# The first token tile's expert choice by halves of four heads, and query products ahead of later modulation

**Profile.** One profiled execution on the slowest core, in us unless ns is written; L12 is line 12 of the kernel. 1 busy time (PEld: TensorE's weight loads), 2 busy tenths in 40 slices (PEclk: granted clock), 3 DMA queues, 4 the chain that ended last, 5 costly groups with the idle time before them and its releaser, 6 DMA issues. The chain is left out here.

```text
span 4879.9 us, 35987 instructions
## 1 busy us (share of the span) xinstructions
PE 2503.0 (51%) x11521; PEld 1161.8 (24%) x11521; DVE 2715.7 (56%) x6317; ACT 534.9 (11%) x1129; POOL 2691.7 (55%) x2676
## 2 busy tenths in 40 slices
PE   7986788523323343343347775688802322333344
PEld 3435555201000000010014532365600000000001
DVE  2128657876676656666554400475798677655420
ACT  1017541000000000000000000354100000000000
POOL 1102300567677776776777774140176777777775
PEclk9988999766556556566569988799956666555568
DMA  6510021899999999999999998101299999999998
GB/s 206 181 50 13 17 93 43 341 355 408 406 391 398 407 404 396 408 404 396 408 393 397 403 405 335 58 20 70 86 409 387 409 407 378 401 408 408 409 394 358
DMA packets 472535, 1495.98 MB, mean 307 GB/s; under 512 B 59506, under 2 KB 116550, under 8 KB 468766
## 3 DMA queue, kind: packets, MB, share of 16 engines
q0 software_dynamic: 368640, 1342.34, 69.7%
q1 hardware_dynamic: 71112, 101.97, 6.1%
q10 hardware_dynamic: 32598, 49.39, 3.0%
HBM read 1477.38 MB, written 16.14 MB: 306 GB/s over the span
## 5 line engine op out<-in xcount | busy, mean ns | idle before, releaser
L1585 POOL DMA_INDIRECT experts_U<-in_peer_u_dram,experts_expert x1280 | 1236.8, 966 | 900.6 <-DVE experts_expert L1380 489.0
L1995 PE MATMUL experts_acc<-experts_V,experts_lent 128*32 128x512 f32 x4480 | 896.9, 942 | 1471.5 <-DMA experts_V<-in_peer_v_dram,experts_turned 1470.3
L2171 DVE CUSTOM_DVE_ANT_0 experts_U<-experts_U,experts_acc 128x1024 f32<-128x1024 f32 x952 | 1155.6, 1220 | 744.6 <-DMA experts_U<-in_peer_u_dram,experts_expert 736.0
L1604 POOL DMA_INDIRECT experts_V<-in_peer_v_dram,experts_turned x1120 | 1129.5, 1008 | 492.6 <-issue 312.4
L1995 PEld LDWEIGHTS experts_acc<-experts_V,experts_lent 128*32 128x32 f32 x4480 | 179.0, 147 | 2095.7 <-issue 2093.4
L2171 DVE CUSTOM_DVE_ANT_0 experts_U<-experts_U,Y 128x1024 f32<-128x1024 f32 x328 | 401.6, 1225 | 384.9 <-DMA experts_U<-in_peer_u_dram,experts_expert 384.2
L429 PE MATMUL proj_acc<-W,HT 128*128 128x512 f32 (+2 forms) x832 | 319.7, 543 | 4.2 <-DMA W<-in_w_in_dram 2.7
L2116 DVE TENSOR_TENSOR experts_lent<-experts_acc,experts_G 128x1024 f32<-128x1024 f32 x10 | 12.2, 1222 | 359.3 <-PE experts_acc L1995 359.3
L429 PEld LDWEIGHTS proj_acc<-W,HT 128*128 128x128 f32 x832 | 157.1, 191 | 166.0 <-issue 138.6
L1931 PE MATMUL experts_keys<-experts_QT,Y 128*128 128x240 f32 (+1 forms) x832 | 186.1, 383 | 11.4 <-DMA experts_QT<-in_w_in_dram 10.3
L514 DVE COPY PR<-proj_acc 128x512 f32<-128x512 f32 (+2 forms) x52 | 32.3, 624 | 278.4 <-PE proj_acc L429 278.4
(11 more groups left out here) (288 smaller groups left out, 3478.7 us busy)
## 6 DMA issues: line engine op xcount, KB each, us to landing
experts_YT<-in_ada_w_dram SPq DMA_DIRECT2D x24, 1024.0 KB, 16.5
experts_U<-in_peer_u_dram,experts_expert POOLq DMA_INDIRECT x1280, 8.8
W<-in_w_in_dram SPq DMA_DIRECT2D x9, 2048.0 KB, 10.4
experts_V<-in_peer_v_dram,experts_turned POOLq DMA_INDIRECT x1120, 8.9
proj_ada<-in_ada_w_dram ACTq DMA_DIRECT2D x16, 1024.0 KB, 5.8
experts_QT<-in_w_in_dram ACTq DMA_DIRECT2D x12, 960.0 KB, 17.5
PR<-in_ada_w_dram SPq DMA_DIRECT2D x8, 1024.0 KB, 17.1
experts_U<-in_w_out_dram SPq DMA_DIRECT2D x4, 2048.0 KB, 9.3
```

What stands on the lines that cost most here:

```text
L1585: pool.indirect_dma_start(s.U[:, n % RING], None, u_rows, bass.IndirectOffsetOnAxis(ap=s.expert[:, j % 2, k:k + 1], axis=0)).then_inc(ug[n ...
L1604: pool.indirect_dma_start(into, None, v_rows, bass.IndirectOffsetOnAxis(ap=s.turned[:, i % 2, e:e + 1], axis=0)).then_inc(done, 16)
L1995: mm = nc.tensor.matmul(acc[32 * c:32 * c + 32, i % 2, half], s.spread[:, e * 32:e * 32 + 32], v_slot(V * GROUP + c)[0][:, 512 * half:512 ...
L2171: nc.vector.tensor_tensor_reduce(out=s.U[:, n % RING], in0=s.U[:, n % RING], in1=h, scale=1.0, scalar=0.0, op0=ALU.mult, op1=ALU.add, accu ...
```

**Starting point.**

| | before |
|---|---|
| median of 3 runs | 4886.67 us (4880.89 to 4888.04) |
| profiled execution's own time | 4881.73 us |
| its span | 4879.9 us |
| VectorE busy | 2715.7 us (56%) |
| GpSimd busy | 2691.7 us (55%) |
| TensorE matmul busy | 2503.0 us (51%) |
| HBM read | 1477.38 MB, 306 GB/s over the span |
| gathers' DMA queue | 1342.34 MB, 69.7% of 16 engines |

**Reference program.**

```python
def peer_ffn(h, wq, subkeys, u, v):
    hb = h.reshape(-1, PEER_TOKEN_BLOCK, D)

    def block(hx):
        tb = hx.shape[0]
        q = (hx @ wq).reshape(tb, PEER_HEADS, 2, PEER_HALF)
        s1 = jnp.einsum('thd,nd->thn', q[:, :, 0], subkeys[0]).astype(jnp.float32)
        s2 = jnp.einsum('thd,nd->thn', q[:, :, 1], subkeys[1]).astype(jnp.float32)
        v1, i1 = lax.top_k(s1, PEER_TOPK)
        v2, i2 = lax.top_k(s2, PEER_TOPK)
        cand = (v1[..., :, None] + v2[..., None, :]).reshape(tb, PEER_HEADS, -1)
        cid = (i1[..., :, None] * PEER_NKEYS + i2[..., None, :]).reshape(tb, PEER_HEADS, -1)
        top, pos = lax.top_k(cand, PEER_TOPK)
        eid = jnp.take_along_axis(cid, pos, axis=-1)
        gate = jax.nn.softmax(top, axis=-1)
        act = jax.nn.gelu(jnp.einsum('td,thkd->thk', hx, u[eid]).astype(jnp.float32))
        return jnp.einsum('thk,thkd->td', (gate * act).astype(hx.dtype), v[eid])

    return lax.map(block, hb).reshape(B, L, D)
```

**Change tried.**

`select` is divided into `shift_scores`, `split_places`, `choose` and `soften`. For tile 0 of each layer `retrieve_by_halves` searches heads 0 to 3, chooses their experts, then does the same for heads 4 to 7. What of this is left when the last tile's transposes are evacuated runs beside the first dot products, one piece in each slot; the pieces of tile 1 follow when it is used up. Fourteen more pieces run ahead of tile 3's residual. `first_step` makes all eight wide queries ahead of the scores of tile 1 and passes modulation 0 and 1 on its way; modulation 2 and 3 come behind the scores. The first V rows are asked for from slot 92 on, not 76, the transposed experts of tile 0 are copied in slot 76, not 48, and ScalarE makes the first softmax's exponentials behind the queries' evacuation.

```diff
--- before.py
+++ after.py
@@ -1324,60 +1324,73 @@
     link.hold(at)
 
 
-def select(nc, dve, link, s, sems, l, j, place):
-
-    largest = s.top[:, :, 0:1]
-    nc.vector.tensor_tensor(s.soft[:].rearrange("p (h k) -> p h k", k=TOPK), s.top[:], stretch(largest, TOPK),
+def shift_scores(nc, s, sems):
+
+    nc.vector.tensor_tensor(s.soft[:].rearrange("p (h k) -> p h k", k=TOPK), s.top[:], stretch(s.top[:, :, 0:1], TOPK),
                             ALU.subtract).then_inc(sems.shifted, 1)
-    pos = s.pos[:].rearrange("p h k -> p (h k)")
-    nc.vector.tensor_scalar(s.part[:, 0], pos, 4, None, ALU.logical_shift_right)
-    at = link.mark(nc.vector.tensor_copy(s.partf[:, 1], pos))
+
+
+def split_places(nc, link, s, first, count):
+
+    heads = slice(first * TOPK, (first + count) * TOPK)
+    pos = s.pos[:, first:first + count].rearrange("p h k -> p (h k)")
+    part, partf, rank = s.part[:, :, heads], s.partf[:, :, heads], s.sel[:, 2, heads]
+    nc.vector.tensor_scalar(part[:, 0], pos, 4, None, ALU.logical_shift_right)
+    at = link.mark(nc.vector.tensor_copy(partf[:, 1], pos))
     yield
     link.hold(at)
-    at = link.mark(nc.vector.tensor_scalar(s.partf[:, 0], s.partf[:, 1], float(WIDE * TOPK), float(WIDE - TOPK), ALU.is_ge, ALU.mult))
+    at = link.mark(nc.vector.tensor_scalar(partf[:, 0], partf[:, 1], float(WIDE * TOPK), float(WIDE - TOPK), ALU.is_ge, ALU.mult))
     yield
     link.hold(at)
-    at = link.mark(nc.vector.tensor_scalar(s.part[:, 1], s.partf[:, 0], float(TOPK - 1), None, ALU.add))
+    at = link.mark(nc.vector.tensor_scalar(part[:, 1], partf[:, 0], float(TOPK - 1), None, ALU.add))
     yield
     link.hold(at)
-    at = link.mark(nc.vector.tensor_tensor(s.part[:, 1], pos, s.part[:, 1], ALU.bitwise_and))
-    nc.vector.tensor_copy(s.idxf[:], s.idx[:])
+    at = link.mark(nc.vector.tensor_tensor(part[:, 1], pos, part[:, 1], ALU.bitwise_and))
+    nc.vector.tensor_copy(s.idxf[:, :, first:first + count], s.idx[:, :, first:first + count])
     yield
     link.hold(at)
-    nc.vector.tensor_copy(s.partf[:], s.part[:])
+    nc.vector.tensor_copy(partf, part)
     at = link.mark(nc.vector.tensor_scalar(pos, pos, 2, None, ALU.logical_shift_right))
     yield
     link.hold(at)
-    at = link.mark(nc.vector.tensor_copy(s.sel[:, 2], pos))
+    at = link.mark(nc.vector.tensor_copy(rank, pos))
     yield
     link.hold(at)
-    at = link.mark(nc.vector.scalar_tensor_tensor(out=s.partf[:, 0], in0=s.sel[:, 2], scalar=float(WIDE - TOPK), in1=s.partf[:, 0],
+    at = link.mark(nc.vector.scalar_tensor_tensor(out=partf[:, 0], in0=rank, scalar=float(WIDE - TOPK), in1=partf[:, 0],
                                                   op0=ALU.add, op1=ALU.max))
     yield
+    link.hold(at)
+
+
+def choose(nc, link, s, sems, l, place, first):
+
     HH = PH // 2
-    for a in range(0, PH, HH):
-        heads = slice(a * TOPK, (a + HH) * TOPK)
-        for half in range(2):
-            link.hold(at)
-            at = link.mark(nc.vector.tensor_tensor(s.hot[:], stretch(s.partf[:, half, heads].rearrange("p (n o) -> p n o", o=1), TOPK),
-                                                   bcast(s.iota, 1, HH * TOPK), ALU.is_equal))
-            yield
-            link.hold(at)
-            hot = s.hot[:].rearrange("p (h k) j -> p h k j", h=HH)
-            at = link.mark(nc.vector.tensor_tensor(hot, hot, bcast(s.idxf[:, half, a:a + HH], 2, TOPK), ALU.mult))
-            yield
-            link.hold(at)
-            at = link.mark(nc.vector.tensor_reduce(s.sel[:, half, heads], s.hot[:], AX_X, ALU.add))
-            yield
-        link.hold(at)
-        at = link.mark(nc.vector.scalar_tensor_tensor(out=s.sel[:, 2, heads], in0=s.sel[:, 0, heads], scalar=float(NKEYS),
-                                                      in1=s.sel[:, 1, heads], op0=ALU.mult, op1=ALU.add))
+    heads = slice(first * TOPK, (first + HH) * TOPK)
+    for half in range(2):
+        at = link.mark(nc.vector.tensor_tensor(s.hot[:], stretch(s.partf[:, half, heads].rearrange("p (n o) -> p n o", o=1), TOPK),
+                                               bcast(s.iota, 1, HH * TOPK), ALU.is_equal))
         yield
         link.hold(at)
-        at = link.mark(nc.vector.tensor_scalar(s.chosen[:, place, heads], s.sel[:, 2, heads], float(l * EXPERTS), None, ALU.add))
+        hot = s.hot[:].rearrange("p (h k) j -> p h k j", h=HH)
+        at = link.mark(nc.vector.tensor_tensor(hot, hot, bcast(s.idxf[:, half, first:first + HH], 2, TOPK), ALU.mult))
         yield
         link.hold(at)
-        nc.vector.tensor_copy(s.expert[:, place, heads], s.chosen[:, place, heads]).then_inc(sems.chosen, 1)
+        at = link.mark(nc.vector.tensor_reduce(s.sel[:, half, heads], s.hot[:], AX_X, ALU.add))
+        yield
+        link.hold(at)
+    at = link.mark(nc.vector.scalar_tensor_tensor(out=s.sel[:, 2, heads], in0=s.sel[:, 0, heads], scalar=float(NKEYS),
+                                                  in1=s.sel[:, 1, heads], op0=ALU.mult, op1=ALU.add))
+    yield
+    link.hold(at)
+    at = link.mark(nc.vector.tensor_scalar(s.chosen[:, place, heads], s.sel[:, 2, heads], float(l * EXPERTS), None, ALU.add))
+    yield
+    link.hold(at)
+    nc.vector.tensor_copy(s.expert[:, place, heads], s.chosen[:, place, heads]).then_inc(sems.chosen, 1)
+    yield
+
+
+def soften(nc, dve, link, s, sems, j, place):
+
     dve.wait_ge(sems.soft, j + 1)
     soft = s.soft[:].rearrange("p (h k) -> p h k", k=TOPK)
     at = link.mark(nc.vector.tensor_reduce(s.sums[:, 0], soft, AX_X, ALU.add))
@@ -1393,7 +1406,22 @@
 def retrieve(nc, dve, link, s, sems, ps, l, j, place):
     for h in range(PH):
         yield from search(nc, dve, link, s, sems, ps, PH * j + h)
-    yield from select(nc, dve, link, s, sems, l, j, place)
+    shift_scores(nc, s, sems)
+    yield from split_places(nc, link, s, 0, PH)
+    for first in (0, PH // 2):
+        yield from choose(nc, link, s, sems, l, place, first)
+    yield from soften(nc, dve, link, s, sems, j, place)
+
+
+def retrieve_by_halves(nc, dve, link, s, sems, ps, l):
+
+    for first in (0, PH // 2):
+        for h in range(first, first + PH // 2):
+            yield from search(nc, dve, link, s, sems, ps, h)
+        yield from split_places(nc, link, s, first, PH // 2)
+        yield from choose(nc, link, s, sems, l, 0, first)
+    shift_scores(nc, s, sems)
+    yield
 
 
 def softmax_exp(nc, act, s, sems, j):
@@ -1424,9 +1452,10 @@
     MOD_AT, MOD_ADD = [4, 10, 16, 22], [56, 104]
     STEP_AT, SIDE_AT = [0, 4, 8, 12], 8
     EXPERTS_AT, WEIGHTS_AT, WTR_AT = 9, 2, 1
-    OUT_AT, TURNED_AT, HELD_AT = 28, 48, 40
+    OUT_AT, HELD_AT = 28, 40
+    TURNED_AT = [76] + [48] * (T - 1)
     HELD_STEPS = T - 1 if more else T
-    AHEAD_AT = {0: [76 + 4 * n for n in range(RING)], 1: [96 + 4 * n for n in range(RING)]}
+    AHEAD_AT = {0: [92 + 4 * n for n in range(RING)], 1: [96 + 4 * n for n in range(RING)]}
     LEAD, LAG = RING // 2, RING
     ALONE = 5 * RING
     LENT = ALONE // (2 * RING)
@@ -1714,7 +1743,6 @@
                 act.wait_ge(ev1, len(order))
                 act.wait_ge(hs, 1)
                 hold_h(0)
-                softmax_exp(nc, act, s, sems, 0)
                 act.wait_ge(hs, T)
                 queries(1)
                 for h in range(PH):
@@ -1723,6 +1751,7 @@
                         i = wide[2 * b][1]
                         ins = nc.scalar.activation(s.QT[:, i:i + 2, h], wide_bank(h, b).rearrange("p (i n) -> p i n", n=P), ACT.Copy)
                     ins.then_inc(qev, 1)
+                softmax_exp(nc, act, s, sems, 0)
                 def load_chunk(c):
                     cols = slice(240 * c, 240 * c + WIDTHS[c])
                     act.dma_start(next_w[:, c % 2, :, 0:WIDTHS[c]], m.w_in[l + 1].rearrange("(k p) n -> p k n", p=P)[
@@ -1948,16 +1977,16 @@
                     nc.tensor.transpose(tr[:, 0:P], s.chosen[:, j % 2], m.ident).then_inc(etr, 1)
 
                 def first_step():
+                    for h in range(PH):
+                        if more and h in (0, 4):
+                            modulation(h // 4)
+                        wide_queries(h)
+                    turn_experts(0)
                     scores(1, 0)
-                    for n in range(4):
+                    for n in (2, 3):
                         if more:
                             modulation(n)
-                        wide_queries(2 * n)
-                        wide_queries(2 * n + 1)
-                        if n == 0:
-                            turn_experts(0)
-                        if n == 3:
-                            scores(1, 1)
+                    scores(1, 1)
                 def beside(j, g):
                     if j < T - 1 and g in STEP_AT:
                         scores(j + 1, STEP_AT.index(g))
@@ -2058,7 +2087,7 @@
                                                         op0=ALU.mult, op1=ALU.mult))
                     nc.vector.tensor_tensor(Y[:, t], Y[:, t], sh[:, x], ALU.add).then_inc(hs, 1)
 
```

(15 more changed lines are left out.)

**Outcome.** Change in run time: +0.43%.

| | before | after |
|---|---|---|
| median | 4886.6 us (8 runs, 4880.89 to 4889.75) | 4907.8 us (8 runs, 4900.08 to 4912.34) |
| span of the profiled execution | 4879.9 us | 4897.7 us |
| first U row of layer 0 leaves | 845.59 | 843.37 |
| longest stop of the gathers in layer 0 | 35.39 us, at slot 76 | 57.35 us, at row 21 |
| first V row that lands in the U ring, layer 0 | 1063.57 | 1090.75 |

The ratio of after to before is 1.0043, 95% interval 1.0032 to 1.0054: the kernel is about 21 us slower. The page hardly shows why: GpSimd and VectorE are as busy as before.

The account below looks back on a forecast made before the run. The prediction took the row gathers to bound the expert stage. From 4886.67 us it added 18 us lost in layer 0 and subtracted 8 us gained in layer 1, giving about 4897 us, range 4872 to 4918.

Parts of the forecast that it names:

- The removed stop: Layer 0: the 35.39 us stop before the first V row, behind the last wide query products, would go.
- The term of the new stop: Layer 0, slot 12: VectorE stands some 60 us for tile 1's first scores, which TensorE reaches near 928.
- The chain on TensorE: Layer 0: 840.62 + 6, then 16.15, 56 of wide products and about 9 for two modulations and scores, near 928.
- the gathers' earlier start: Layer 0: gathers no longer wait for half the choice, estimated at 6 us.
- The term of layer 0: Layer 0: from 928, 107 U and 8 V rows at about 1.29 us end near 1076, against 1057.90; 18 us lost.
- The term of layer 1: Layer 1: dots start near 3503, not 3524.70, but carry 23 us of search; 8 us gained.
- The other side: Tile 1's scores before VectorE asks, or a stop some 25 us shorter: about 4865 us; chance of faster 0.20.

**Why the prediction held, and which terms were off.**

**The forecast.** It was a kernel 10 us slower (4897 us, range 4872 to 4918): a removed stop, a new and longer one, a loss of 18 us in layer 0 and a gain of 8 us in layer 1. The kernel was 21 us slower, within the range but twice the change. The wait was foreseen, and both terms were sized too small; as they have opposite signs, a part of the two misses cancelled, which is luck.

**The main cause.** The changed kernel is 21 us slower (4907.8 against 4886.6 us) because TensorE makes the first scores of tile 1 only behind all eight wide query products, at 930.06, while VectorE, whose work is in one fixed order, asks for them in slot 12 of tile 0's dot products, at 873.8. VectorE stood 57.06 us, the ring of eight was not emptied, and GpSimd stopped the gathers for 57.35 us; from 884 to 930 us the DMA moved 0 GB/s. With only these scores put back ahead of the products in layer 0 the changed kernel took 4850.7 us, and in the stretch from 874 to 930 us the DMA moved 406 GB/s instead of 59, beside the same 139 matmuls. With the scores left late, but VectorE's search of tile 1 begun in slot 60 instead of slot 12, it took 4857.47 us. With the new order alone in the kernel before, no choice by halves, it took 4907.11 us. So it is the meeting of a late product with an early wait, and neither the order without such a wait nor the pieces of the choice.

**The removed stop.** The prediction said that the 35 us wait of the first V row would go. It did. With tile 1's scores put first its gain is seen freed from the new stop: the first V row in the U ring (the first gather behind tile 0's U rows that needs a buffer of theirs) leaves at 1039.39, where the kernel before had 1063.57. So 24.2 of the 35.4 us arrive. The 135 steps from the first gather to the last U row took 1.40 us each there, against 1.31 before with the stop taken out; six of these twelve us lie in the first 20 steps, where the slots now carry a piece of the choice each. The old stop was the end of a chain of which the prediction named the wait for a modulation chunk, and not what held the chunk. Timelines of VectorE and of SyncE's DMA queue in the kernel before:

```profile
928.91 0.66 DVE L2191 TENSOR_TENSOR experts_adarows<-experts_adarows,experts_mod 2x512 f32<-2x512 f32 x1
```

```profile
929.88 0.39 SPq L1658 DMA_DIRECT2D experts_YT<-in_ada_w_dram  x1
```

The third chunk was asked for only at 929.88, after VectorE's add in slot 56, and TensorE took it up at 946.38, 16.5 us later. The wide products stood behind that chunk, the V rows behind the products. Of TensorE's 48.88 us, 32.4 had passed before the chunk was asked for: two thirds of the wait came from the order of waits, and one third from the load.

**The term of the new stop** was put at some 60 us with TensorE reaching the scores near 928. Measured were 57.06 us and 930.06. VectorE asked at 873.8 and not near 868: of its eight steps left for tile 0, which the prediction called short, four took 1.22 us. The chain on TensorE held: 16.02 us of tile 1's queries, 55.46 us of wide products, 7.24 us of modulation. Its start was off: the prediction let the queries begin 6 us later than before, and they began 10.96 us later (851.58 against 840.62). TensorE waited 7.36 us for the search, because the choice of the first half stands ahead of the search of the second, and the products of the later tiles followed, the transposes right behind the wait at a granted clock of 0.50 (801 to 808.2 us), where the kernel before made them at 1.00. The same delay took the gathers' earlier start: 2.2 us (843.37 against 845.59), where 6 had been estimated.

**The term of layer 0** was put at 18 us, from a last U row at 1076 against 1057.90. That row left at 1084.10, so the term measured 26.2 us. The prediction's count puts the first row after the stop at 929.3 (928 and one step of 1.29); it left at 932.72, which is 3.4 of the 8 us that are missing. The rest is the pace: 114 steps from 932.72 to 1084.10 took 1.33 us each, and the prediction had 1.29.

**The term of layer 1** was put at 8 us gained and measured 13.8: from the transposed keys to the first V row in the U ring 285.43 us, before 299.26. The reading behind it was right. The first dot product came 22.2 us earlier by the same count, and the second half of the search, which now runs beside the first dot products, took part of that back.

**What the sum did not have.** The rest of layer 0, behind the first V row in the U ring, was 3.9 us longer in the changed kernel. It was 4 to 9 us longer in all four kernels with the choice by halves and 0.9 us shorter in the one with the new order alone. A part shows at once: V rows wait for TensorE's first weighted sums 3.62 us before and 4.49 to 9.08 us with the halves. Eight gathers after that first V row the lag on the kernel before is 1.3 us in the changed kernel, 2.0 with the scores put first, 4.2 with the halves alone (TensorE's order and the V rows' slots as before) and 6.3 with the later search, and 0.1 with the new order alone. With the halves the softmax's division of tile 0 stands behind its last dot product (0.8 us in the trace of the halves alone), and the scores of tile 1 that TensorE makes ahead of the first weighted sum wait 0.68 to 4.26 us for VectorE's search, longest with the later search, where the kernel before had no such wait. Neither was tried apart, and the other microseconds stay open. This drift is why the halves alone gave nothing: 4884.71 us against 4884.48 for the kernel before beside it, since layer 1's 12.2 us were spent by 10.4 in layer 0. 27.2 us at layer 0's first V row, 3.9 in its rest, 13.8 gained up to layer 1's first V row and 0.6 lost behind it make 17.8, by which the profiled span grew. The medians differ by 21.2; the other 3.4 us are not placed, since the profiled execution of the changed kernel was quicker than its timed runs.

**The other side** that the prediction named, a time about 4865 us if the scores of tile 1 came before VectorE asks, is what the two remedied kernels show: 4850.7 us with the scores put first and 4857.47 us with the search of tile 1 begun in slot 60. The condition was right, and the price too cautious by 8 to 14 us.

The Trainium skill's page "PSUM — Partial Sum Buffer" states, under "Engine vs sequencer instructions", that VectorE's queue is strictly first in, first out and that matmuls start and complete in program order. The trace agrees: VectorE's dot products, whose rows had been asked for by 874.43, stood for 57.06 us behind one MAX8, and the scores came at 930.06 behind the wide products. The Trainium skill's page "DMA: Bandwidth & Descriptors" gives 435 GB/s as the fabric's ceiling (Specifications). With the stop removed the gathers ran at 406 GB/s from 874 to 930 us. An estimate from the page's figure leaves 7% in the pace; more is to be had where the gathers stand still.

**What to carry to other kernels.**

When a product is moved later on one engine, look up who waits for it and in which place of that engine's fixed order: here a wait of 57 us in slot 12 cost more than the 35 us stop that the move took away, and moving one small product (0.72 us) back made the kernel 0.7% faster than the kernel before, asking for it in slot 60 0.6%. Whether the choice by halves has a share in that was not tried: alone it gained 12.2 us in layer 1, lost 10.4 in layer 0 and left the time as it was. A small ring makes the two stops one: with eight buffers GpSimd's last gather before the stop ended at 875.4, 1.6 us after VectorE's last dot product, and from 884 us on the DMA moved nothing until the stop was over. An earlier start is worth what the ring and the shared engine let through: in layer 1, 31.8 us of earlier gathers became 13.8 us.

**What the runs showed that was not expected.**

The wait of 48.88 us for a modulation chunk, which looked like a slow load beside saturated gathers, was mostly a load asked for late: 16.5 us from the request to its use, but asked for only after slot 56's add. Beside the stop, TensorE's granted clock was 1.00, its upper level of 2.4 GHz, from 874 to 930 us in the changed kernel and in the one with tile 1's first scores put back, with the DMA at 59 GB/s and at 406 GB/s: the traffic did not lengthen the products, 27.73 us for each four heads in both.
